# Keeping eight tiles of x in SBUF, loading w_in in four row slabs, and moving the bias and pooling set-up in a streaming encoder layer

## Chip, cores and metric

The kernel runs on all 8 cores of one Trainium2 chip, each with its own prompt sequence and its own four sample streams; the cores don't talk to one another. The metric is the device time of the slowest core in microseconds. Engines are named as in the profile: PE is TensorE, PEld its weight loads, DVE VectorE, ACT ScalarE, POOL GpSimd, SP SyncE; SPq, ACTq and POOLq are their DMA issues. PEclk is TensorE's granted clock: 1.00 is 2.4 GHz, 0.50 is 1.2 GHz, and a number between them is a mean over a stretch that holds both.

## What is computed

One layer for 2048 prompt rows and 64 sample rows of width 1024 for each core:

```python
h = rmsnorm(x);  z = h @ w_in               # q 8x64 | k 2x64 | v 2x64 | u 512
a = sliding-window attention of q, k, v      # window 128 in chunks of 64, T5 bias, per-head sink
m = (trailing means of u over 2/4/8/16 - u) @ w_pool * scale
x = x + rmsnorm(concat(a, m) @ w_out)
x = x + rmsnorm(SwiGLU(rmsnorm(x)))          # w_gate, w_up 1024x2816, w_down 2816x1024
x = x + sigmoid(x @ w_ple_gate) * (p @ w_ple)
```

Outputs are x of prompt and samples, and the last rows of k, v and u.

## The kernel before

**Tiles and stages.** Rows come in 17 tiles t of 128 (tile 16 holds the 64 sample rows); two tiles form a slot s of 256 columns. Stage one is a loop of 41 steps n with 36 attention items (32 chunks of 64 queries, 4 sample streams), four to a slot. Stage two is the feed-forward part in six groups of up to three tiles (`GROUPS`), with 22 chunks c of gate and up (`gate_up`), then `down`, and the last product (`ple_rows`). The first 16 gate and up chunks of group 0 already run in steps 30 to 40 (`GU_AT`).

**Order.** Each engine runs a program written out by hand (`tensor`, `scalar`, `vector`, `gpsimd`, `sync`); engines meet through semaphores. For one step PE does `scores(n)`, `p_times_v(n-3)`, pieces of the next slot's projections (`proj`, `v_rows`), `p_transposes(n-2)`, and by tables (`TR1_AT`, `WO_AT`, `TR2_AT`) transposes of a normalised tile (`norm_transposes`) and `w_out_rows`, of tile 0 in step 6. DVE does `biased_max`, ACT `exps`, DVE `reciprocals`, POOL `normalise` for an item. POOL also makes the rstd values (`rstd`), the four pooling sums of a slot (`window_sum`, k from 0 to 3, each on what the one before it made) and issues every weight load, since these cast to bf16, on one queue. SP issues x loads and stores; ACT the small constants.

**Opening.** w_in (`wA`) is loaded in two column halves on POOL's queue: 0 to 639 (q and k) at once, and 640 to 1279 (v and u) once the first half and the bias rows have landed. x tiles 2 and 3 wait for the first half, tiles 4 to 6 for the second (SP). The relative bias goes through DRAM: table times one-hot, `rsb`, `rb_dram`, then `Hk` as overlapping rows, one piece of 192 values for each row and pair of heads, then two products with `j2` into PSUM and copies to `bias`. PE then runs scores of item 0, the transposes of tiles 2 and 3, and, once the second half is there, v and u of slot 0, before item 1. POOL does pooling sums of slot 0 in steps 1 and 2 and issues `wo` (w_out) in step 1.

**x and its copies.** x is loaded twice: for the norm into a ring of three (`xn`), and for the residual into a ring of two (`xr`), where `mix_residual` adds the mixer's output (it waits for `ld_xr`). `x1_store` writes the sum to `sc_x` in DRAM; the load of tile t+2 into `xr` waits for the store of tile t. `x1_load` reads it back for the second norm. The two `w_out_rows` banks are free only when `mix_residual` has read them.

**Gate and up weights.** Blocks 0 to 3 (512 columns, `wg0..3`, `wu0..3`) are issued by POOL in steps 4, 8, 12, 16; block 4 in step 31, since it lies where stage one's tensors were, and `w_down` in three parts in steps 34, 38 and at the end of stage one.

## Time and profile before

| | us |
|---|---|
| median of 3 runs (lowest, highest) | 816.42 (816.13, 817.04) |
| the profiled run, slowest core (core 4) | 818.43 |
| its span, first to last instruction | 816.6 |
| spans of the 8 cores | 807.3 to 816.6 |
| PE busy | 766.3 (94%) |
| DVE, ACT, POOL busy | 343.6, 288.2, 211.7 |
| DMA: packets, MB, mean rate | 71182, 89.54, 110 GB/s |

The profile is of one execution, on its slowest core unless another is named. A busy share is a mean over stages that are bound by different things, so it says little by itself: what counts is the stretch in which TensorE idles or runs at the lower clock, and what it waited for there. Matmuls overlap by their pipeline, so starts are more telling than durations. A DMA's time to landing runs from its issue to its semaphore and includes what stands before it in its queue.

### The profile page before, as it was taken

The numbers are of one execution on the slowest core, as the hardware profiler recorded it, in microseconds if no ns is written. First come the engines' busy times: TensorE is split into PE (matmuls) and PEld (weight loads), VectorE is DVE, ScalarE is ACT, GpSimd is POOL, SyncE is SP. The second block draws the span as 40 slices with busy tenths as digits, with TensorE's granted clock in tenths as the row PEclk, the third lists the DMA queues.
The fourth block names the chain that finished last, engine by engine and source line by source line (L and its number), as shares of the span: only waits on it lengthen the run. The fifth ranks groups of instructions, "written<-read, shape, count | busy, mean of one in ns | idle before, by whom it ended". The sixth has DMA issues, their size and how long they took to land.

```text
span 816.6 us, 12922 instructions; the slowest of 8 cores (807.3 to 816.6 us)
## 1 busy us (share of the span) xinstructions
PE 766.3 (94%) x4972; PEld 462.1 (57%) x5020; DVE 343.6 (42%) x750; ACT 288.2 (35%) x736; POOL 211.7 (26%) x278
## 2 busy tenths in 40 slices
PE   2789999899899999999999999999999999999997
PEld 1567777565555554555545555455554775466643
DVE  3383777776765431513224223322323333332125
ACT  1374778677552231223312222122311232222133
POOL 1274777556631122300320003200120003200010
PEclk9787999999999999999999999999999999999999
DMA  8999699944259798922440223202340035222001
GB/s 158 179 211 200 126 215 234 199 136 146 100 125 192 170 163 199 172 49 81 126 108 16 71 71 105 68 17 71 80 124 0 18 97 127 46 64 56 1 2 64
DMA packets 71182, 89.54 MB, mean 110 GB/s; under 512 B 36488, under 2 KB 52746, under 8 KB 71121
## 3 DMA queue, kind: packets, MB, share of 16 engines
q0 software_dynamic: 22800, 32.02, 24.9%
q1 hardware_dynamic: 47313, 56.04, 23.4%
q10 hardware_dynamic: 1008, 0.65, 0.4%
q8 instruction: 40, 0.66, 0.3%
q14 instruction: 21, 0.17, 0.1%
HBM read 89.01 MB, written 17.66 MB: 131 GB/s over the span
## 4 chain that ended last, share of the span: by engine, by line
PE 67%; DMA 2%; DVE 2%; issue 1%; POOL 1%; ACT 1%; SPq 0%; ACTq 0%; DVEq 0%; POOLq 0%
PE PS L612 19%; PE PS L589 17%; PE PS L596 17%; PE PS L687 6%; PE PS L571 2%; PE PS L677 1%; DMA pT<-pbf 1%; DMA y_p<-xn 1%; DMA xn<-sc_x 1%; POOL hb L1476 0%; DVE PS L1293 0%; ACT sig_x L980 0%; PE PS L661 0%; DVE xn L1297 0%; PE PS L532 0%
## 5 line engine op out<-in xcount | busy, mean ns | idle before, releaser
L589 PE MATMUL PS<-hT,wg 128*128 128x384 bf16 (+2 forms) x1056 | 179.2, 313 | 3.0 <-ACT sg L914 2.4
L596 PE MATMUL PS<-hT,wu 128*128 128x384 bf16 (+2 forms) x1056 | 179.1, 313 | 0.8 <-DVE actT L1247 0.8
L589 PEld LDWEIGHTS PS<-hT,wg 128*128 128x128 bf16 x1056 | 102.2, 98 | 60.5 <-ACT sg L914 3.2
L596 PEld LDWEIGHTS PS<-hT,wu 128*128 128x128 bf16 x1056 | 103.2, 98 | 55.2 <-DVE actT L1247 1.0
L1247 DVE TENSOR_TENSOR actT<-PS,sg 128x384 bf16<-128x384 f32 (+2 forms) x116 | 60.2, 519 | 153.8 <-PE PS L596 142.6
L914 ACT ACTIVATE sg<-PS 128x384 f32<-128x384 f32 (+2 forms) x116 | 53.1, 458 | 147.4 <-PE PS L589 116.6
L438 PE MATMUL PS<-hT,wA 128*128 128x256 bf16 (+1 forms) x576 | 77.7, 293 | 3.8 <-DMA wA<-w_in 3.8
L1420 POOL TENSOR_SCALAR stats<-stats 128x1 f32<-128x1 f32 (+1 forms) x50 | 12.5, 251 | 241.8 <-ACT hb L820 104.6
L1464 POOL TENSOR_TENSOR Pn<-Sb,stats 128x768 bf16<-128x768 f32 (+3 forms) x36 | 47.3, 1315 | 83.6 <-DVE stats L1206 77.9
L438 PEld LDWEIGHTS PS<-hT,wA 128*128 128x128 bf16 x576 | 59.1, 104 | 15.7 <-issue 4.2
L892 ACT ACTIVATE Sb<-Sb,stats 128x193 f32<-128x193 f32 (+3 forms) x132 | 57.6, 444 | 21.6 <-DVE stats L1192 20.6
L612 PE MATMUL PS<-wd_b,actT 128*128 128x512 bf16 (+1 forms) x264 | 63.2, 379 | 0.4
L612 PE MATMUL PS<-wd_c,actT 128*128 128x512 bf16 (+1 forms) x271 | 63.4, 379 | 0.1
L1491 POOL DMA_DIRECT2D pbf<-p_p x16 | 9.0, 565 | 202.2 <-DMA pT<-pbf 202.2
L1256 DVE SCALAR_TENSOR_TENSOR PS<-PS,stats,gb 128x1024 f32<-128x1024 f32 x16 | 20.7, 1292 | 90.8 <-POOL stats L1423 90.6
L687 PE MATMUL PS<-wpg,x2T 128*128 128x512 bf16 x256 | 57.9, 379 | 0.0
L820 ACT ACTIVATE hb<-xn 128x1024 bf16<-128x1024 f32 (+1 forms) x34 | 35.8, 1053 | 38.5 <-DMA xn<-sc_x 25.5
L612 PE MATMUL PS<-wd_a,actT 128*128 128x512 bf16 (+1 forms) x197 | 48.1, 379 | 0.5 <-issue 0.2
L924 ACT ACTIVATE x2b<-PS 128x1024 bf16<-128x1024 f32 x14 | 14.3, 1024 | 94.4 <-PE PS L612 82.4
L1293 DVE SCALAR_TENSOR_TENSOR PS<-sig_x,PS 128x1024 f32<-128x1024 f32 x14 | 17.2, 1229 | 68.6 <-ACT sig_x L980 68.6
L612 PEld LDWEIGHTS PS<-wd_b,actT 128*128 128x128 bf16 (+1 forms) x272 | 26.8, 99 | 31.9
L612 PEld LDWEIGHTS PS<-wd_c,actT 128*128 128x128 bf16 (+1 forms) x272 | 26.8, 98 | 31.9
(170 smaller groups left out, 944.7 us busy)
## 6 DMA issues: line engine op xcount, KB each, us to landing
xn<-x_p SPq DMA_DIRECT2D x16, 512.0 KB, 7.0
xr<-x_p SPq DMA_DIRECT2D x16, 512.0 KB, 6.0
sc_x<-xr SPq DMA_DIRECT2D x16, 512.0 KB, 7.4
xn<-sc_x SPq DMA_DIRECT2D x16, 512.0 KB, 4.0
xn<-sc_x POOLq DMA_DIRECT2D x11, 512.0 KB, 4.6
y_p<-xn SPq DMA_DIRECT2D x11, 512.0 KB, 2.6
wg<-w_gate POOLq DMA_DIRECT2D x4, 1024.0 KB, 17.6
wu<-w_up POOLq DMA_DIRECT2D x4, 1024.0 KB, 23.8
```

The lines of the kernel that those rows point to most:

```text
L438: m = pe.matmul(PF[bank][:, j * n:(j + 1) * n], wA[:, k, wc:wc + 128], hT[s % 2][:, k, 0:n], start=(k == 0), stop=(k == 7))
L589: m = pe.matmul(PF[gbank][:, 0:n], wg[blk][:, k, cc:cc + 128], hT2[:, k, 0:n], start=(k == 0), stop=(k == 7))
L596: m = pe.matmul(PF[ubank][:, 0:n], wu[blk][:, k, cc:cc + 128], hT2[:, k, 0:n], start=(k == 0), stop=(k == 7))
L612: m = pe.matmul(PF[bank + hf][0:rows, :], actT[:, c, j * 128:j * 128 + rows], wd(c)[:, hf * 512:(hf + 1) * 512], start=(c == 0), stop=(c = ...
L687: m = pe.matmul(PF[4 + hf][0:rows, :], x2T[:, k, 0:rows], wpg[:, k, hf * 512:(hf + 1) * 512], start=(k == 0), stop=(k == 7))
L820: act.activation(out=hb[n % 2][0:rows, :], in_=src[0:rows, :], func=AF.Square, scale=1.0 / 32.0, accum_out=stats[0:rows, c:c + 1]).then_in ...
L892: act.activation(out=Sb[a % 2][:, pi, 0:1 + nk], in_=Sb[a % 2][:, pi, 0:1 + nk], func=AF.Exp, bias=stats[:, c0 + pi:c0 + pi + 1], scale=1. ...
L914: act.activation(out=sg[:, 0:GN[g]], in_=PF[b][:, 0:GN[g]], func=AF.Silu).then_inc(a_sg, 1)
L1247: dve.tensor_tensor(out=actT[:, c, 0:n], in0=PF[P.bank(uk)][:, 0:n], in1=sg[:, 0:n], op=ALU.mult).then_inc(d_act, 1)
L1256: dve.scalar_tensor_tensor(out=pq[0:rows, :], in0=pq[0:rows, :], scalar=stats[0:rows, c + 4:c + 5], in1=gb[0:rows, :], op0=ALU.mult, op1=A ...
L1293: dve.scalar_tensor_tensor(out=PQ[3][0:rows, :], in0=sig(t)[0:rows, :], scalar=1.0, in1=PQ[3][0:rows, :], op0=ALU.add, op1=ALU.mult).then_ ...
L1464: pool.tensor_tensor(out=Pn[a % 2][:, 0:np_, k0:k0 + nk], in0=Sb[a % 2][:, 0:np_, 1:1 + nk], in1=stats[:, c0 + 8:c0 + 8 + np_].unsqueeze(2 ...
```

## The change

- w_in is loaded in four slabs of 256 rows (all 1280 columns), issued one behind the other on POOL. PE works on slot 0 slab by slab (`first_slot`): after each it adds that slab's part of all 9 column chunks and of v of both tiles into five banks, which are full after the fourth. The transposes of tiles 2 and 3 stand between slabs 1 and 2, the two bias products between 2 and 3. x tiles 2 and 3 wait for nothing; tiles 4 to 6 for the last slab.
- `Hk` is read in runs of 960 values for each of 128 rows (the columns of the table are put in another order, and `j2` with it). The sample bias has a semaphore of its own and its product moves into step 0, the copy into step 1; the sinks' product moves ahead of the projections. Only the sink columns of the score banks are zeroed, not whole banks.
- x tiles 0 to 7 get their own buffers `xe`, in the room of `wg2`, `wg3`, `wu2`, `wu3`; norm, residual add and store all use them, and tiles 0 to 2 are read in place for the second norm. `xr` loads begin with tile 8. Blocks 0 and 1 of gate and up are issued in steps 6 and 13, block 2 in 24, behind the stores of tiles 4 to 7, block 3 in 28, behind the stores of tiles 0 to 3 and the second norm of tile 2.
- Pooling sum 0 of slot 0 is in step 0, sums 1 and 2 in step 1, sum 3 in step 2. The rstd of tile 5 is ahead of `normalise` in step 3. The load of `Vsc` moves from step 1 to 20. The second norm's steps for tiles 0 to 2 are one or two earlier.

```diff
+    xe = [nc.alloc_sbuf_tensor_at("xe%d" % t, [128, 1024], F32, offset=16512 + (24576, 24576 + 32768, 16384, 16384 + 32768)[t // 2] + 4096 * (t % 2)) for t in range(8)]
...
-    SQ2_AT, HB2_AT, TR2_AT = {24: 0, 26: 1, 28: 2}, {25: 0, 27: 1, 29: 2}, {26: 0, 28: 1, 30: 2}
+    SQ2_AT, HB2_AT, TR2_AT = {23: 0, 25: 1, 26: 2}, {24: 0, 26: 1, 27: 2}, {25: 0, 27: 1, 28: 2}
...
-    X1_SP = (0, 1, 2, 4, 5)
+    X1_SP = (4, 5)
...
+        def x_rows(t):
+
+            return xe[t] if t < 8 else xn[t % 3]
+
+        def x1_rows(t):
+
+            return xe[t] if t < 8 else xr[t % 2]
+
+        def x1_stored(t):
+
+            return (st_xe[t], 16) if t < 8 else (st_x1[t % 2], 16 * ((t - 8) // 2 + 1))
...
+            def first_slot(kp):
+
+                pe.wait_ge(ld_wA[kp], 16)
+                for z in ZG[0]:
+                    bank = P.bank(("z", 0, z))
+                    for j, oc in enumerate(z):
+                        wc = (oc if oc < 5 else oc + 1) * 128
+                        for k in (2 * kp, 2 * kp + 1):
+                            m = pe.matmul(PF[bank][:, j * 256:(j + 1) * 256], wA[:, k, wc:wc + 128], hT[0][:, k, 0:256], start=(k == 0 and j == 0),
+                                          stop=(k == 7 and j == len(z) - 1))
+                    if kp == 3:
+                        m.then_inc(full[bank], 1)
+                for t in range(2):
+                    for k in (2 * kp, 2 * kp + 1):
+                        m = pe.matmul(PF[2][:, t * 128:(t + 1) * 128], hT[0][:, k, t * 128:(t + 1) * 128], wA[:, k, 640:768], start=(k == 0 and t == 0),
+                                      stop=(k == 7 and t == 1))
+                if kp == 3:
+                    m.then_inc(full[2], 1)
+
             def v_rows(t):
...
+            norm_weights(0, 0)
...
+            take_first_slot()
+            first_slot(0)
+            first_slot(1)
+            norm_transposes("n1", 2, 0)
+            norm_transposes("n1", 3, 1)
+            first_slot(2)
...
-            bank = next(ring)
-            for s, v in P.take(("sinks",), bank, (d_bias, 4)):
-                pe.wait_ge(s, v)
-            pe.wait_ge(ld_sink, 48)
-            pe.matmul(PF[bank][:, 0:5], sel[0:10, :], snk[0:10, 0:5], start=True, stop=True)
-            pe.matmul(PF[bank][:, 5:149], j2[:, 1, :], Hks[:], start=True, stop=True).then_inc(full[bank], 1)
+                pe.matmul(PF[bank][:, 0:384], j2[:, 0, :], Hk[:, pi:pi + 2, 0:192], start=True, stop=True).then_inc(full[bank], 1)
+            first_slot(3)
...
+                if n == 0:
+                    bank = next(ring)
+                    for sm, v in P.take(("hks",), bank, (d_bias, 3)):
+                        pe.wait_ge(sm, v)
+                    pe.wait_ge(ld_hks, 16)
...
-                if n == 0:
-                    norm_transposes("n1", 2, next(ring))
-                    norm_transposes("n1", 3, next(ring))
-                    v_rows(0)
-                    v_rows(1)
-                    for z in z_of(0, 5, 7):
-                        proj(0, z)
...
-                act.dma_start(out=Hk[hh * 64:(hh + 1) * 64, :, :], in_=bass.AP(tensor=rb_dram.tensor, offset=hh * 256, ap=[[1, 64], [512, 4], [1, 192]])).then_inc(ld_hk, 16)
-            act.dma_start(out=Hks[:], in_=bass.AP(tensor=rb_dram.tensor, offset=48, ap=[[256, 8], [1, 16], [1, 144]])).then_inc(ld_hk, 16)
+                act.dma_start(out=Hk[hh * 64:(hh + 1) * 64, :, :].rearrange("q j t -> q (j t)")[:, 0:960], in_=bass.AP(tensor=rb_dram.tensor, offset=hh * 1024, ap=[[1, 64], [1, 960]])).then_inc(ld_hk, 16)
+            act.dma_start(out=Hks[:], in_=bass.AP(tensor=rb_dram.tensor, offset=48, ap=[[256, 8], [1, 16], [1, 144]])).then_inc(ld_hks, 16)
+            for t in range(2, 4):
+                row_squares("n1", t)
...
-                dve.wait_ge(ld_xr[t % 2], 16 * (t // 2 + 1))
+                if t >= 8:
+                    dve.wait_ge(ld_xr[t % 2], 16 * ((t - 8) // 2 + 1))
...
-            pool.dma_start(out=wA[:, :, 0:640], in_=w_in_v[:, :, 0:640]).then_inc(ld_wA[0], 16)
+            for kp in range(4):
+                pool.dma_start(out=wA[:, 2 * kp:2 * kp + 2, :], in_=w_in_v[:, 2 * kp:2 * kp + 2, :]).then_inc(ld_wA[kp], 16)
             pool.wait_ge(g_half, 1)
-            for t in range(2):
-                rstd("n1", t)
-            pool.wait_ge(ld_wA[0], 16)
-            pool.wait_ge(ld_hk, 48)
-            pool.dma_start(out=wA[:, :, 640:1280], in_=w_in_v[:, :, 640:1280]).then_inc(ld_wA[1], 16)
-            for t in range(2, 4):
+            for t in range(4):
                 rstd("n1", t)
             pool.dma_start(out=ckb[:], in_=ck.rearrange("b k c -> k b c")).then_inc(ld_ck, 16)
             for n in range(STEPS):
                 i, cc = n // 4, n % 4
-                if cc == 1 and n in HB1_AT and n > 1:
+                if (cc == 1 and n > 1 or n == 3) and n in HB1_AT:
                     rstd("n1", HB1_AT[n])
                 if 0 <= n - 1 < NITEM:
                     normalise(n - 1)
-                if cc != 1 and n in HB1_AT:
+                if not (cc == 1 and n > 1 or n == 3) and n in HB1_AT:
                     rstd("n1", HB1_AT[n])
                 if n - 1 in WO_AT:
                     rstd("mp", WO_AT[n - 1])
-                if n == 0:
-                    rstd("n1", HB1_AT[1])
                 if n in HB2_AT:
                     rstd("n2", HB2_AT[n])
                 if n == 1:
                     pool.dma_start(out=wo[:], in_=w_out.rearrange("(k p) c -> p k c", p=128)).then_inc(ld_wo, 16)
+                if n == 20:
                     pool.dma_start(out=Vsc[:], in_=cv.rearrange("b k c -> k b c")).then_inc(ld_vsc, 16)
-                part = cc - 1 if i == 0 else cc
-                if i < 8 and part in (0, 1):
+                if n < 3:
+                    for k in ((0,), (1, 2), (3,))[n]:
+                        window_sum((0, 0), k)
+                elif i < 8 and cc in (0, 1):
                     for w in WINDOWS[i]:
-                        for k in ((0, 1), (2, 3))[part]:
+                        for k in ((0, 1), (2, 3))[cc]:
                             window_sum(w, k)
-                if n in (4, 8, 12, 16):
-                    load_gate_up(n // 4 - 1)
+                if n in (6, 13):
+                    load_gate_up((n - 6) // 7)
+                if n == 24:
+                    for t in range(4, 8):
+                        pool.wait_ge(*x1_stored(t))
+                    load_gate_up(2)
+                if n == 28:
+                    for t in range(4):
+                        pool.wait_ge(*x1_stored(t))
+                    pool.wait_ge(*hb_done(19))
+                    load_gate_up(3)
                 if n == 31:
                     x1_load(3)
                     full_of(("ust",))
...
                     if t < 16 and t + 1 not in X1_SP:
                         x1_load(t + 1)
                     if t == 5:
-                        pool.wait_ge(st_x1[1], 16 * 8)
+                        pool.wait_ge(*x1_stored(15))
                         pool.dma_start(out=wpg[:], in_=w_pg.rearrange("(k p) c -> p k c", p=128)).then_inc(ld_wpg, 16)
                         pool.dma_start(out=wpe[:], in_=w_ple.rearrange("(k p) c -> p k c", p=128)).then_inc(ld_wpe, 16)
                         p_load(0)
...
 
         def sync(sp):
             def xn_load(t):
-                if t >= 3:
-                    sp.wait_ge(*hb_done(t - 3))
+                if t >= 7:
+                    sp.wait_ge(*hb_done(t - 3 if t >= 11 else t - 5))
                 src = x_p[t * 128:(t + 1) * 128, :] if t < 16 else x_s[:, :]
-                sp.dma_start(out=xn[t % 3][0:rows_of(t), :], in_=src).then_inc(ld_xn[t % 3], 16)
+                sp.dma_start(out=x_rows(t)[0:rows_of(t), :], in_=src).then_inc(ld_xe[t] if t < 8 else ld_xn[t % 3], 16)
 
             def xr_load(t):
-                if t >= 2:
-                    sp.wait_ge(st_x1[t % 2], 16 * (t // 2))
+                if t >= 10:
+                    sp.wait_ge(*x1_stored(t - 2))
                 src = x_p[t * 128:(t + 1) * 128, :] if t < 16 else x_s[:, :]
                 sp.dma_start(out=xr[t % 2][0:rows_of(t), :], in_=src).then_inc(ld_xr[t % 2], 16)
 
             def x1_store(t):
                 sp.wait_ge(d_x1, 2 * (t + 1))
-                sp.dma_start(out=sc_x[t, 0:rows_of(t), :], in_=xr[t % 2][0:rows_of(t), :]).then_inc(st_x1[t % 2], 16)
+                sp.dma_start(out=sc_x[t, 0:rows_of(t), :], in_=x1_rows(t)[0:rows_of(t), :]).then_inc(*((st_xe[t], 16) if t < 8 else (st_x1[t % 2], 16)))
 
             def x1_load(t):
 
-                sp.wait_ge(*hb_done(16 + t if t > 0 else 15))
-                sp.wait_ge(st_x1[t % 2], 16 * (t // 2 + 1))
+                sp.wait_ge(*hb_done(16 + t))
+                sp.wait_ge(*x1_stored(t))
                 sp.dma_start(out=xn[0][0:rows_of(t), :], in_=sc_x[t, 0:rows_of(t), :]).then_inc(ld_x1, 16)
 
             def xs_load(t):
                 if t >= 3:
                     sp.wait_ge(st_y[t % 3], 16 * (t // 3))
-                sp.wait_ge(st_x1[t % 2], 16 * (9 if t == 2 else t // 2 + 1))
+                sp.wait_ge(*x1_stored(t))
+                if t == 2:
+                    sp.wait_ge(*x1_stored(16))
                 sp.dma_start(out=xs2[t % 3][0:rows_of(t), :], in_=sc_x[t, 0:rows_of(t), :]).then_inc(ld_xs[t % 3], 16)
 
             def norm_transposes(t):
...
             sp.dma_start(out=identf[:], in_=c_ident[:, :]).then_inc(ld_identf, 16)
             xn_load(1)
             sp.dma_start(out=invc[:], in_=c_invc[:, :]).then_inc(ld_invc, 16)
-            sp.wait_ge(ld_wA[0], 16)
             xn_load(2)
             xn_load(3)
-            sp.wait_ge(ld_wA[1], 16)
+            sp.wait_ge(ld_wA[3], 16)
             xn_load(4)
             xn_load(5)
             xn_load(6)
             sp.dma_start(out=wplf[:], in_=w_pool.rearrange("g d e -> d g e")).then_inc(ld_wpl, 16)
             sp.dma_start(out=psb[:], in_=bass.AP(tensor=pool_scale.tensor, offset=0, ap=[[0, 128], [128, 4], [1, 128]])).then_inc(ld_wpl, 16)
             sp.dma_start(out=spx[0:15, :, :], in_=spool.rearrange("b t c -> t b c")).then_inc(ld_spx, 16)
-            xr_load(0)
             sp.dma_start(out=gb[:], in_=bass.AP(tensor=g_mix_post.tensor, offset=0, ap=[[0, 128], [1, 1024]])).then_inc(ld_gb[0], 16)
             sp.wait_ge(d_wpl, 1)
-            xr_load(1)
             for t in range(7, 27):
                 if t <= 16:
                     xn_load(t)
-                if t == 20:
-                    x1_load(1)
-                if t == 21:
-                    x1_load(2)
                 if 0 <= t - 10 <= 16:
                     x1_store(t - 10)
-                if t == 18:
-                    x1_load(0)
-                if 2 <= t - 8 <= 16:
+                if t in (14, 15):
+                    xr_load(t - 6)
+                if 10 <= t - 8 <= 16:
                     xr_load(t - 8)
                 if t == 21:
                     sp.wait_ge(a_v, 17)
```

## Rows read from the trace of the kernel before

**Rows 1.** Spans and mean granted clock of the cores.
```profile
core 1: 815.3 us, clock 0.986
...
core 4: 816.6 us, clock 0.984
```

**Rows 2.** Waits of TensorE, 0 to 60 us: total, times, longest.
```profile
PE PS L451 <- DMA wA<-w_in: 3.0, 1, 3.0
PE PS L421 <- ACT hb L829: 2.5, 2, 2.3
...
PE PS L507 <- ACT aT L898: 0.8, 1, 0.8
```

**Rows 3.** The same on core 4, 60 to 240 us, then on core 1, all.
```profile
PE PS L571 <- DVE xr L1139: 3.6, 1, 3.6
...
PE PS L571 <- DVE xr L1139: 2.3, 1, 2.3
```

**Rows 4.** Timeline of TensorE: start, us, line, operation, count [idle before].
```profile
34.19 1.87 PE L451 MATMUL PS<-wA,hT 128*128 128x128 bf16 x16 [2.99 <-DMA wA<-w_in]
35.85 5.57 PE L438 MATMUL PS<-hT,wA 128*128 128x256 bf16 x32
41.35 0.29 PE L489 MATMUL PS<-kT,qT 64*128 64x128 bf16 x4
...
59.46 0.51 PE L489 MATMUL PS<-kT,qT 64*128 64x192 bf16 x4
...
73.93 0.34 PE L489 MATMUL PS<-kT,qT 64*128 64x192 bf16 x4
...
76.63 0.81 PE L571 MATMUL PS<-wo,aT 128*128 128x512 bf16 x3
```

**Rows 5.** Windows: busy (count) by engine, then PEclk, DMA share, GB/s.
```profile
0.00:10.00 10.00, 2.13 (x6) 1.09 (x6) 1.94 (x7) 3.58 (x5) 2.51 (x11) 1.00 0.73 158
...
10.00:20.00 10.00, 3.54 (x24) 2.61 (x25) 5.27 (x7) 0.00 (x0) 1.14 (x2) 1.00 0.92 156
...
38.00:39.00 1.00, 1.00 (x6) 0.72 (x5) 0.00 (x0) 0.13 (x1) 0.00 (x0) 0.50 0.94 234
...
60.00:70.00 10.00, 9.98 (x67) 8.66 (x68) 2.67 (x13) 1.57 (x5) 7.91 (x9) 0.67 1.09 228
```

**Rows 6.** DMA issues in 0:20, 20:40, 40:70: count, KB, us to landing.
```profile
wA<-w_in POOLq DMA_DIRECT2D x1, 1280.0 KB, 17.0
...
wA<-w_in POOLq DMA_DIRECT2D x1, 1280.0 KB, 13.3
...
wo<-w_out POOLq DMA_DIRECT2D x1, 2048.0 KB, 25.5
...
wg<-w_gate POOLq DMA_DIRECT2D x1, 1024.0 KB, 14.0
wu<-w_up POOLq DMA_DIRECT2D x1, 1024.0 KB, 20.9
```

**Rows 7.** Timeline of POOL around items 0 and 1.
```profile
42.88 0.99 POOL L1521 DMA_DIRECT2D wo<-w_out  x1
...
44.64 2.01 POOL L1451 TENSOR_TENSOR winA<-uT 128x1080 f32<-128x1080 f32 x1
```

**Rows 8.** DMA issues in 100:160, load queue in 160:240 (packets, MB, share).
```profile
xr<-x_p SPq DMA_DIRECT2D x4, 512.0 KB, 8.3
...
sc_x<-xr SPq DMA_DIRECT2D x4, 512.0 KB, 11.5
...
q0 software_dynamic: 547, 1.01, 7.3%
```

**Rows 9.** Timeline of TensorE on core 1, its first w_out.
```profile
72.94 1.03 PE L571 MATMUL PS<-wo,aT 128*128 128x512 bf16 x4
```

**Rows 10.** Chain of waits at w_down; DMA issues in 240:320.
```profile
309.47 10.74 PE PS L612 x49
...
wd_c<-w_down POOLq DMA_DIRECT2D x1, 2048.0 KB, 24.4
```

More of the change, by code:

```diff
@@ L366, in build_program @@
         ld_wd = [sem("ld_wd%d" % i) for i in range(3)]
+        ld_xe = [sem("ld_xe%d" % t) for t in range(8)]; st_xe = [sem("st_xe%d" % t) for t in range(8)]
         ld_xn = [sem("ld_xn%d" % i) for i in range(3)]
@@ L439, in proj, with take_first_slot @@
                 m.then_inc(full[bank], 1)
+            def take_first_slot():
+                for z in ZG[0]:
+                    bank = next(ring)
+                    done = (a_qk, N_qk[0, z[-1] if z != (1, 2) else 1, 0]) if z[0] < 5 else (d_u, N_u[0, z[0], 0])
+                    for sm, v in P.take(("z", 0, z), bank, done):
+                        pe.wait_ge(sm, v)
+                P.take(("v", 0), 2, (a_v, 2))
+                P.place["v", 1] = P.place["v", 0]
+                pe.wait_ge(d_hT["n1"], 2)
+            def first_slot(kp):
+                pe.wait_ge(ld_wA[kp], 16)
+                for z in ZG[0]:
+                    bank = P.bank(("z", 0, z))
[12 more added lines that the diff above has]
+                    m.then_inc(full[2], 1)
             def v_rows(t):
@@ L1316, in vector @@
                 dve.tensor_copy(out=bias[:, pi:pi + 2, 1:193], in_=PF[P.bank(("bias", pi))][:, 0:384].rearrange("p (a t) -> p a t", a=2)).then_inc(d_bias, 1)
-            full_of(("sinks",))
-            dve.tensor_copy(out=bias[:, :, 0:1], in_=PF[P.bank(("sinks",))][:, 0:4].unsqueeze(2)).then_inc(d_bias, 1)
-            dve.tensor_copy(out=bias_s[:], in_=PF[P.bank(("sinks",))][:, 4:149]).then_inc(d_bias, 1)
-            dve.wait_ge(d_bias, 4)
+            dve.wait_ge(d_bias, 2)
+            for kv in range(2):
+                dve.memset(S4[:, kv, :, 0:1], 0.0).then_inc(d_zero, 1)
+            dve.wait_ge(d_snk, 2)
             for n in range(STEPS):
```

94 lines of the change are left out of this document (53 added, 41 removed).

## The prediction

> **What bounds the kernel now.** I read the spans of the cores first: the slowest decides, and its 816.6 us of span [rows 1] belong to a profiled run of 818.4 us, so 1.8 us lie around the span; that run is 2.0 above the median of 816.42. Then the waits of TensorE. It is busy 94% of the span, so three things can shorten it: less idle time, less time at the lower of its two clock levels, fewer instructions. The change removes next to no matmul. The long waits are nearly all in the first 60 us, for w_in (3.0) and for the normalised rows of a tile (2.5, of which 2.3 for tile 5) [rows 2]; one is far behind, 3.6 us at w_out, for a residual add that itself waits for the second load of x [rows 3]. The timeline of TensorE dates the opening [rows 4]: the right half of w_in lets it go at 34.19, items proper begin with the scores of item 1 at 41.35, item 5 begins at 59.46, item 6 at 73.93, w_out of tile 0 at 76.63. The windows show the clock [rows 5]: 0.50 of full (1.2 GHz) at 38 us, after an idle piece, and a mean of 0.67 over 60 to 70, again after an idle piece. So item 5, 14.5 us long, is mostly slow clock. The DMA engines are full from 10 us on [rows 5]. Behind 80 us the kernel is TensorE's own work.
>
> **Part 1, w_in in four slabs.** Before, the second half takes 13.3 us from issue and lands at 34.1 [rows 4, 6], so it was issued at 20.8, behind the first (17.0) and the bias rows. Now all four are issued at once (four issues of 1 us on POOL, ahead of its first wait: the statistics of tiles 0 and 1 lose nothing). The bytes are the same, and so are those of x tiles 0 to 3 and the bias rows that share the engines. The share was 0.73 and 0.92 in the first two windows [rows 5]: 2.7 + 0.8 us unused, of which I leave 2.0 to the start, where nothing can move yet. That gives 1.5 us, and ckb (0.1 MB, some 0.5 us) now stands behind the slabs: the last slab at 32. Bounds 30 (the windows behind 20 may hold gaps too) and 35 (x tiles 2 and 3 run ahead, and slabs cost more than halves). On the price of being cut up: wg and wu of a block, 1 MB each, are issued 1 us apart and land 14.0 and 20.9 us after issue, so 7.9 us apart with other traffic beside [rows 6], in line with 13.3 for 1.28 MB; a transfer that stands in the queue shows no start-up of its own. The Trainium skill, "DMA: Bandwidth & Descriptors", section "Anatomy of one DMA — SWDGE (gpsimd) path", speaks against slabs: about 2 us fixed for each transfer. By it two more would add 4 us and the last slab would land at 36, all else equal; the spacing of wg and wu does not bear that out.
>
> Three slabs' matmuls are done under the loads. Behind the last stand 18 matmuls of 256 columns and 4 of 128. TensorE has idled before them, so I take the low clock: 32 such matmuls took 5.57 us [rows 4] while the clock was 0.50 for most of it [rows 5], which is 18 at 0.213 and 14 at half of that; so 18 x 0.213 + 4 x 0.107 = 4.3. Scores of item 0 at 32 + 4.3 + 0.4 (the last copy) = 36.7, item 1 some 1.2 behind, once VectorE has read the banks: **37.9 against 41.35** (bounds 34 and 41). The copies of q and k are spread as banks fill. The bias rows, in 128 pieces instead of 512, are wanted only ahead of slab 3: nothing, as the load of it covers them; zeroing 4 columns of PSUM instead of 1024: nothing.
>
> **Part 2, pooling sums in items 0 to 2.** POOL did two of four sums in each of items 1 and 2; the first takes 2.01 us [rows 7], the next two 1.5 and 1.1. Now the first is in item 0, two are in item 1, the last in item 2, and tile 5's rstd goes ahead of normalise(2). Queued behind: normalise(0) waits for the first sum, which begins behind VectorE's maximum and u copies, 2.9 after scores(0): the sum ends 4.9 after, normalise(0) 5.6 after, tile 4's rstd 6.4 after, so w_out's weights are issued at 43.1, and the sums of 2.6 end at 46.7, 8.8 us behind item 1's start; before they ended at 48.2 [rows 7], 6.9 behind. So normalise(1) comes 1.9 later relative to its item; TensorE has 4.4 + 4.4 us of projections ahead of its users, and isn't held. The gain is tile 5's wait, 2.3. Items 1 to 5 took 18.1 us, with 3.3 of idle pieces [rows 2]: bounds a gain of 3.3 and a loss of 1.9. Item 5 at 37.9 + 18.1 − 2.3 = **53.7**. The extra copy and matmul of the sample bias hide in items 0 and 1.
>
> **Part 3, item 5 and the clock.** At full clock its work is some 8.3 us: its pieces at the slow level are about 12 us long. With less idle time ahead, less of it is slow: I take 10.5 (bounds 8.3 and 14.5). Item 6 at 64.2, w_out of tile 0 a further 2.7: 66.9.
>
> **Part 4, what is late next: w_out's weights.** Issued at 42.88 [rows 7], landed 25.5 later at 68.4 [rows 6], 8 us ahead of use. The issue stays at 43.1. Two tiles of the second load of x go from this stretch, tiles 7 to 10 are asked for earlier. I take 23.5: 66.6 (bounds 64 and 69). Both arrive near **66.8: w_out starts 9.8 us earlier on core 4**.
>
> **Part 5, x once.** Eight loads of 0.5 MB and three of the written rows disappear. wg and wu of blocks 2 and 3 move from items 12 and 16 to 24 and 28, as x lies in their place. The wait of 3.6 us [rows 3] was bought by the chain store, load, add under full DMA; tile 7 no longer loads: −3.6. The load queue was nearly empty in 160 to 240 (7.3% [rows 8]); now two blocks stand in it. A block takes 15.8 us alone (2 x 7.9), 24 with other traffic; issued near 177 and 205, landed 200 and 229, used (chunks 8 and 12) behind 245: hidden. Block 4 comes 6 us later for it, the last part of w_down perhaps 4. That part is used 18 us into w_down's matmuls, at 309.47 + 18 = 327.5, and landed 24.4 us after an issue at 296.4, at 320.8 [rows 10]: it had 6.7 us to spare and keeps 3; if not, it costs up to 5. x tiles 10 to 16 meet these blocks: 0 to 3.6 us, as that wait; I take 0, for they start with two tiles in hand. POOL's issues in items 24 and 28, 1.9 us each, have normalise queued behind them, whose users come later still: 0, up to 1. The norms of tiles 0 to 2, one or two items earlier, may gain up to 1.
>
> **Sum.** Core 4: 816.6 − 9.8 − 3.6 = 803.2. But core 1 starts w_out at 72.94 [rows 9] and the landing binds it too: 815.3 − 6.1 − 2.3 (its own residual wait) = 806.9. The slowest core decides: 806.9, + 1.8 = 808.7 for a profiled run, − 2.0 for the median, and rounded: **806.5**.
>
> **The rivals.** (1) Less: the last slab lands as late as the old half (34 to 35), the slow clock stays in item 5, w_out's weights land at 69, or the idle time ahead of them brings the slow level for some us more. w_out starts at 70 to 72 and core 1 gains 3.2 to 5.2 in all: 811 to 815. For it: full DMA in all windows. (2) More: w_out's weights are no bound and no stretch is slow; w_out at 62 to 64 on all cores: 798 to 802. Against it: the 25.5 us. (3) Slower: blocks 2 and 3 share a stretch with x loads, stores, block 4 and w_down. Two tiles need a store (11.5) and a load (8.3), 19.8 us when DMA is full [rows 8], and TensorE takes 22.6 for them; w_down's last part has 6.7 us. I work out a backlog of 6 us on the load queue at item 31; from 22 on, w_down and the adds stop TensorE for more than the opening gives back: 818 to 825. (4) The opening isn't shorter: tiles 2 and 3's transposes and the bias matmuls, now ahead of slabs 2 and 3 in TensorE's queue, hold them, or all slabs finish together: 815 to 818.
>
> **How the numbers follow.** Forecast 802 to 811: 0.60. Rival 1: 0.17. Rival 2: 0.07. Rival 4: 0.08, most of it within 0.2%. Rival 3: 0.08. A measurement of this kernel can tell some 0.2% (1.6 us) from no change. Faster 0.86, same 0.06, slower 0.08. The range 798 to 816 leaves out rival 3 and the end of rival 4.
>
> **What would show it.** The last slab's matmuls from 32, in 4.3 us; scores of item 1 near 38; w_out's first matmul at 66 to 67, waiting for its weights or just not; a granted clock near 1.00 in item 5; no wait on the residual add near 145; none at chunks 8, 12, 16 or in w_down. It is wrong if the last slab comes after 35, or if a wait for wg, wu, wd or x of over 2 us stands behind item 24.

## The result and the profile after

The changed kernel takes 810.89 us (median of 7 runs), the kernel before 817.13 beside it: ratio 0.993 [0.991, 0.995], the brackets being the 95% interval. A second measurement gave 0.991 [0.988, 0.994]. The forecast was 806.5: of 9.9 us forecast, 6.2 came. In some runs one die is over 10% slower at a lower granted clock (one of 933.46 among the seven of the kernel before), and the ratios leave these out. Medians of the kernel before lie between 817.1 and 820.3 in the measurements below, so kernels are compared by their ratio to the kernel before measured beside them, and by the dates of their stages.

The profiled run took 814.87 and was the longest of the seven. Its spans, to be held against [rows 1]:

```profile
core 1: 806.4 us, clock 0.993
...
core 3: 813.1 us, clock 0.984
core 4: 807.8 us, clock 0.991
```

The forecast for core 1 was 806.9 and for core 4 803.2. The slowest core is neither but core 3, so one core misleads. The table gives the start of items 1, 5 and 6, of the first w_out product and of the first w_down product, read from TensorE's timeline on each core, as the median of the eight. The last column is the median of what follows the first w_down product on each core, up to the end of its span. Each run has one such trace.

| kernel | item 1 | item 5 | item 6 | w_out | w_down | rest |
|---|---|---|---|---|---|---|
| before | 40.8 | 58.9 | 72.1 | 74.7 | 305.1 | 507.6 |
| after | 35.3 | 54.2 | 68.7 | 71.5 | 298.8 | 508.2 |
| two slabs | 38.3 | 57.3 | 71.8 | 74.4 | 303.1 | 508.6 |
| x once only | 40.1 | 57.8 | 71.9 | 74.4 | 301.5 | 507.2 |
| sums back | 35.4 | 54.7 | 70.0 | 72.6 | 299.8 | 507.7 |
| cache of 60 rows | 35.1 | 54.0 | 63.3 | 66.8 | 294.1 | 510.3 |
| the same in the kernel before | 41.2 | 59.0 | 67.7 | 70.9 | 301.2 | 509.4 |
| cache of 60 rows, length restored | 34.9 | 53.9 | 63.5 | 66.7 | 294.3 | 507.7 |

After against before: −5.5 at item 1, +0.8 over items 1 to 4, +1.3 in item 5, −3.1 between w_out and w_down; −6.3 at w_down, and nothing more behind it (the rest is 0.6 longer). The timeline of TensorE on core 3 of the changed kernel, to be held against [rows 4]:

```profile
26.61 4.02 PE L473 MATMUL PS<-hT,wA 128*128 128x256 bf16 x18 [2.38 <-DMA wA<-w_in]
...
30.85 2.39 PE L763 MATMUL PS<-Hk,j 128*128 128x384 f32 x4
33.08 2.13 PE L473 MATMUL PS<-hT,wA 128*128 128x256 bf16 x18
...
36.37 0.29 PE L530 MATMUL PS<-kT,qT 64*128 64x128 bf16 x4 [0.33 <-DVE Sb L1248]
...
44.82 0.61 PE L436 MATMUL PS<-ident,hb 128*128 128x128 bf16 x8 [2.49 <-ACT hb L877]
...
52.29 0.61 PE L436 MATMUL PS<-ident,hb 128*128 128x128 bf16 x8
...
55.33 0.35 PE L530 MATMUL PS<-kT,qT 64*128 64x192 bf16 x4 [0.74 <-DVE stats L1244]
...
61.16 5.06 PE L589 MATMUL PS<-identf,spx 15*128 15x15 f32 x32
...
66.55 3.62 PE L451 MATMUL PS<-hT,wA 128*128 128x256 bf16 x16
...
70.61 0.34 PE L530 MATMUL PS<-kT,qT 64*128 64x192 bf16 x4
...
73.24 1.03 PE L612 MATMUL PS<-wo,aT 128*128 128x512 bf16 x4
```

The last slab's 18 products (33.08) begin without a wait, behind the bias products. Tile 5's transposes (52.29) no longer wait here (0.7 us on core 4), but those of tile 4 (44.82) do, 2.49. Item 5, from 55.33 to 70.61, is still long. Its windows (columns as in [rows 5]):

```profile
60.00:62.00 2.00, 2.00 (x23) 1.83 (x21) 0.69 (x1) 0.66 (x2) 2.00 (x3) 1.00 1.08 294
62.00:64.00 2.00, 2.00 (x17) 2.00 (x17) 0.00 (x0) 0.00 (x0) 1.37 (x2) 0.83 0.93 321
64.00:66.00 2.00, 2.00 (x11) 2.00 (x10) 0.00 (x0) 0.00 (x0) 0.00 (x0) 0.50 0.37 147
66.00:68.00 2.00, 2.00 (x13) 1.57 (x13) 1.07 (x3) 1.20 (x4) 0.00 (x0) 0.50 0.00 0
```

TensorE is busy without a gap, and yet the clock falls from 1.00 to 0.50 (1.2 GHz) inside 62 to 64, in the middle of 32 passes of 15 rows and 15 columns each, the sample cache's transposes (16 float32 products, which the trace shows as two passes each). On seven cores of eight it falls within or right behind these passes. Core 0 is the exception:

```profile
58.80 3.74 PE L589 MATMUL PS<-identf,spx 15*128 15x15 f32 x32
```

```profile
62.00:64.00 2.00, 2.00 (x21) 1.84 (x21) 1.08 (x3) 1.10 (x4) 0.47 (x1) 1.00 0.84 296
```

There the same passes keep the clock at 1.00, and item 5 takes 10.7 us instead of the 13.9 to 15.4 of the others. Waits of TensorE on core 3 behind 60 us, against [rows 3]:

```profile
PE PS L548 <- ACT aT L947: 3.4, 5, 1.7
...
PE PS L612 <- DVE xr L1189: 0.2, 1, 0.2
```

The residual wait, 3.6 on core 4 before, is 0.2 here. The page's transfers, against [rows 6] and the table of before:

```profile
DMA packets 68221, 83.86 MB, mean 103 GB/s; under 512 B 36344, under 2 KB 50042, under 8 KB 68161
...
wg<-w_gate POOLq DMA_DIRECT2D x4, 1024.0 KB, 13.1
wu<-w_up POOLq DMA_DIRECT2D x4, 1024.0 KB, 19.0
```

### The profile page after: what moved, and what is told of

Same layout as the page of the kernel before. It is cut to its first block, busy times and chain, and to the rows that moved or that the text cites. A ratio compares the mean times of both kernels' runs of the same rounds, so it can differ in the third digit from the quotient of the medians.

```text
span 813.1 us, 12960 instructions; the slowest of 8 cores (802.9 to 813.1 us)
## 1 busy us (share of the span) xinstructions
PE 771.6 (95%) x5020; PEld 462.8 (57%) x5020; DVE 341.8 (42%) x751; ACT 288.0 (35%) x736; POOL 212.5 (26%) x280
## 4 chain that ended last, share of the span: by engine, by line
PE 63%; DMA 5%; DVE 2%; POOL 2%; issue 1%; ACT 1%; SPq 0%; ACTq 0%; POOLq 0%; DVEq 0%
PE PS L630 17%; PE PS L637 17%; PE PS L653 17%; PE PS L728 6%; DMA xn<-sc_x 3%; PE PS L612 3%; PE PS L718 2%; POOL hb L1534 1%; DMA hT<-hb 1%; DMA y_p<-xn 1%; DMA pT<-pbf 0%; DVE PS L1345 0%; ACT hb L868 0%; POOL stats L1481 0%; DMA x2T<-x2b 0%
## 5 line engine op out<-in xcount | busy, mean ns | idle before, releaser
L451 PE MATMUL PS<-hT,wA 128*128 128x256 bf16 (+1 forms) x504 | 66.7, 288 | 0.0
L451 PEld LDWEIGHTS PS<-hT,wA 128*128 128x128 bf16 x504 | 50.8, 102 | 9.2 <-issue 0.2
L653 PE MATMUL PS<-wd_a,actT 128*128 128x512 bf16 (+1 forms) x204 | 50.9, 387 | 0.0
L653 PEld LDWEIGHTS PS<-wd_c,actT 128*128 128x128 bf16 (+1 forms) x272 | 26.8, 99 | 31.9
L728 PEld LDWEIGHTS PS<-wpg,x2T 128*128 128x128 bf16 x256 | 24.9, 98 | 30.9 <-DMA x2T<-x2b 1.2
```

Of the source, the lines that this page charges most:

```text
L451: m = pe.matmul(PF[bank][:, j * n:(j + 1) * n], wA[:, k, wc:wc + 128], hT[s % 2][:, k, 0:n], start=(k == 0), stop=(k == 7))
L653: m = pe.matmul(PF[bank + hf][0:rows, :], actT[:, c, j * 128:j * 128 + rows], wd(c)[:, hf * 512:(hf + 1) * 512], start=(c == 0), stop=(c = ...
L728: m = pe.matmul(PF[4 + hf][0:rows, :], x2T[:, k, 0:rows], wpg[:, k, hf * 512:(hf + 1) * 512], start=(k == 0), stop=(k == 7))
```

## The experiments

**Two slabs.** The changed kernel with w_in in two slabs of 512 rows: half the transfers, twice the products behind the last.

```diff
-for kp in range(4):
-    pool.dma_start(out=wA[:, 2 * kp:2 * kp + 2, :], in_=w_in_v[:, 2 * kp:2 * kp + 2, :])
+for kp in range(2):
+    pool.dma_start(out=wA[:, 4 * kp:4 * kp + 4, :], in_=w_in_v[:, 4 * kp:4 * kp + 4, :])
```

> The changed kernel, with w_in in two row slabs of 512 rows instead of four of 256, tiles 2 and 3 and the bias products between them. If a transfer more costs nothing in a full queue (theory), the last slab lands at the same time, 33 or a little before, and TensorE has 36 matmuls of 256 columns and 8 of 128 behind it instead of 18 and 4, so item 1 starts 2.2 (high clock) to 5 us (low) later than now (35.3), at 37.5 to 40, and the time is 812 to 815. If each transfer costs some 2 us of its own (rival), the last slab lands about 4 us earlier, and item 1 starts at 34 to 36, time 809 to 811.

Measured: ratio 0.995 [0.993, 0.998], item 1 at 38.3, 3.0 later. TensorE on core 3:

```profile
21.88 6.61 PE L473 MATMUL PS<-hT,wA 128*128 128x256 bf16 x36 [8.02 <-DMA wA<-w_in]
...
32.58 4.09 PE L473 MATMUL PS<-hT,wA 128*128 128x256 bf16 x36
```

On this core the second of two slabs landed 29.6 us after its issue, the last of four 27.0 after one that came 1.4 us later: 31.9 against 30.6. At the median of the cores it is 31.9 against 31.5. So two more transfers cost nothing that can be seen. The Trainium skill ("DMA: Bandwidth & Descriptors", section "Anatomy of one DMA — SWDGE (gpsimd) path") gives a fixed cost of about 2 us for each transfer; an estimate by that figure would have made four slabs the later by 4 us, and these landings do not show it. What slabs buy is that 18 products stand behind the last instead of 36 (2.13 against 4.09 us).

**x once only.** The kernel before with nothing but the x part of the change (tiles 0 to 7 kept, gate and up blocks 2 and 3 issued in items 24 and 28).

```diff
-if n in (4, 8, 12, 16):
-    load_gate_up(n // 4 - 1)
+if n in (6, 13):
+    load_gate_up((n - 6) // 7)
...
-dve.wait_ge(ld_xr[t % 2], 16 * (t // 2 + 1))
+if t >= 8:
+    dve.wait_ge(ld_xr[t % 2], 16 * ((t - 8) // 2 + 1))
```

> The kernel before, with only the part on x: tiles 0 to 7 loaded once and kept, blocks 0 and 1 of gate and up in items 6 and 13, 2 and 3 in 24 and 28, second norms of tiles 0 to 2 earlier. Opening (w_in in column halves, bias rows, pooling sums) as before. Theory: item 1 starts as before (about 41), w_out of tile 0 as before (median of the cores 74.7); the waits for the residual add near 150 (2 to 3.6 us on three cores) are gone, no wait for wg, wu or w_down takes their place, the first gate matmul comes 1.5 to 3.5 us earlier. Time 813.5 to 815.5, that is 2 to 3.5 below before. Rival, that the opening alone carries the gain: 816.5 to 817.5; rival, that the loads moved to items 24 and 28 stop something: over 818.

Measured: ratio 0.996 [0.994, 0.999]. w_out is at 74.4, w_down begins 3.6 earlier. Waits for aT on core 4, 60 to 310 us, in the kernel before and then here:

```profile
PE PS L507 <- ACT aT L898: 5.3, 6, 1.7
```

```profile
PE PS L521 <- ACT aT L915: 3.4, 5, 1.7
```

Core 4 no longer waits for the residual add, where it waited 3.6 [rows 3]; on the other cores this wait is 0.4 at most. The kernel before has it on three cores only, 2.0 to 3.6. So this part is worth 3.6 us at w_down: the residual wait on the cores that had it, and 1.9 of aT waits on core 4. That the aT waits go because the second norms of tiles 0 to 2 come earlier is likely, but no run moves the norms alone. Nothing waits for the moved blocks. The opening was not run alone; in the changed kernel w_out starts 2.9 us earlier than here and w_down 2.7.

**Sums back.** The changed kernel with the pooling sums of slot 0 in items 1 and 2 again.

```diff
-if n < 3:
-    for k in ((0,), (1, 2), (3,))[n]:
-        window_sum((0, 0), k)
-elif i < 8 and cc in (0, 1):
+part = cc - 1 if i == 0 else cc
+if i < 8 and part in (0, 1):
```

> The changed kernel, with only the pooling sums of slot 0 put back to items 1 and 2 (two in each). In the changed kernel the first sum, 38.08 to 40.06 on POOL, lies over a VectorE copy of 4 columns that starts at 38.39 and takes 1.70 us where the like copy one item earlier took 0.17; the maximum of item 1, the exponentials and tile 4's normalised rows come that much later, and TensorE waits 2.5 us for them. Theory: without a sum there that copy takes about 0.2 again, the wait for tile 4 falls from 2.5 to about 1, item 5 starts 16.5 to 18 us behind item 1 instead of 18.9, and the time falls by 0 to 2 us against the changed kernel (810.9), as later sums may cover the rest. Rival, that the sums in item 0 were worth it: item 5 starts 20 us or more behind item 1 and the time is 812 to 813.

Measured: ratio 0.994 [0.991, 0.996]; items 1 to 5 take 19.3 us, with the sums placed 18.9. VectorE in the changed kernel and then with the sums back, core 3:

```profile
35.77 0.17 DVE L1247 COPY Sb<-bias 128x4 f32<-128x4 f32 x1 [1.79 <-PE PS L530]
...
38.39 1.70 DVE L1247 COPY Sb<-bias 128x4 f32<-128x4 f32 x1
```

```profile
34.72 0.17 DVE L1247 COPY Sb<-bias 128x4 f32<-128x4 f32 x1 [2.53 <-PE PS L530]
...
37.34 0.15 DVE L1247 COPY Sb<-bias 128x4 f32<-128x4 f32 x1
```

and GpSimd in the changed kernel:

```profile
38.08 1.98 POOL L1509 TENSOR_TENSOR winA<-uT 128x1080 f32<-128x1080 f32 x1 [14.21 <-DVE uT L1198]
```

The copy of 4 columns in item 1 took 1.70 us and ended with the sum beside it (40.09 and 40.06); with the sum elsewhere it took 0.15. What tile 5's norm wins, the maximum of item 1 loses: from there exps, normalise and tile 4's norm are late. With the sums back, tile 4's transposes wait 1.2 us and tile 5's 1.4 on core 3, instead of 2.5 and none. The Trainium skill ("SBUF — State Buffer", section "SBUF: two separate sides") has a pair of ports that VectorE and GpSimd share as an exclusive lock: an instruction that uses them, a float32 copy from SBUF to SBUF among them, has them to its end, and the other engine is blocked. These rows agree.

The placement isn't the whole of it: with the sums back, items 1 to 5 still take 1.2 us more than in the kernel before (18.1). TensorE's idle time in them, at the median of the cores, was 3.7 us before, 4.0 after and 5.0 with the sums back. What in the new opening lengthens it was not separated.

**Runs of 192.** The changed kernel with the bias rows in runs of 192 values again.

```diff
-act.dma_start(out=Hk[...].rearrange("q j t -> q (j t)")[:, 0:960], in_=bass.AP(..., ap=[[1, 64], [1, 960]]))
+act.dma_start(out=Hk[hh * 64:(hh + 1) * 64, :, 0:192], in_=bass.AP(..., ap=[[1, 64], [256, 4], [1, 192]]))
```

> The changed kernel with one part undone: the bias rows are read in runs of 192 values again instead of runs of 960. Theory (they land long before the bias products, which are held by TensorE's own order): about 380 packets more on ScalarE's queue, bias products at the same time within 0.5 us, time as the changed kernel's (ratio to before 0.993). Rival (shorter runs hold the slabs or land late): the bias products begin later and item 1 starts over 1 us later than 35.3 at the median of the cores.

Measured: ratio 0.994 [0.991, 0.996], 1008 packets on that queue instead of 624, item 1 at 36.4 instead of 35.3 (35.4 in the second measurement). The time doesn't tell them apart; the 1 us at item 1 is as large as the spread between runs, and whether it is real stays open.

**Cache of 60 rows.** The suspicion from the windows was the sample cache's small products. They are merged: four streams of 15 rows are loaded as one block, and 4 products of 60 columns take the place of 16 of 15.

```diff
-for b in range(4):
-    for gi in range(4):
-        m = pe.matmul(PF[bank][:, b * 64 + gi * 16:b * 64 + gi * 16 + 15], spx[0:15, b, gi * 128:(gi + 1) * 128], identf[0:15, 0:15], ...)
+for gi in range(4):
+    m = pe.matmul(PF[bank][:, gi * 64:gi * 64 + 60], spx[0:60, 0, gi * 128:(gi + 1) * 128], identf[0:60, 0:60], ...)
```

> The changed kernel, with the pooling state of the sample streams laid into SBUF as 60 rows and turned by 4 products of 60 columns (8 passes in f32) instead of 16 products of 15 columns (32 passes), in the same place, item 5. Theory: the clock falls to 0.50 at 63.7 us, in the middle of those 32 small matmuls, though TensorE has been without a gap since 57, so it is their small load that brings the lower level. Then with 8 passes the granted clock stays at 1.00 from 61 on, item 5 lasts 9 to 11 us instead of 13.9 (median of the cores), and the time is 805 to 807 against 810.9. Rival, that the idle pieces of 54 to 57 bring both slow stretches: the clock still falls at 63 to 64, item 5 is shorter only by the passes left out (24 at 0.16, some 3.8 us less 0), so 11 to 12 us, and the 10 us behind 61 show a mean clock under 0.8.

Measured: ratio 0.990 [0.987, 0.994]. Item 5 lasts 9.3 us instead of 14.5, w_out starts at 66.8, w_down 4.7 earlier. Core 3, timeline and windows:

```profile
58.91 1.10 PE L588 MATMUL PS<-identf,spx 60*128 60x60 f32 x8
...
60.17 1.91 PE L451 MATMUL PS<-hT,wA 128*128 128x256 bf16 x16
...
62.46 0.34 PE L530 MATMUL PS<-kT,qT 64*128 64x192 bf16 x4
```

```profile
58.00:60.00 2.00, 2.00 (x22) 1.79 (x21) 0.69 (x1) 0.66 (x2) 1.83 (x4) 1.00 1.05 260
60.00:62.00 2.00, 2.00 (x23) 1.82 (x23) 1.96 (x3) 1.63 (x6) 1.95 (x2) 1.00 1.01 312
62.00:64.00 2.00, 2.00 (x25) 1.56 (x23) 1.44 (x9) 2.00 (x6) 1.78 (x2) 1.00 0.82 273
```

The clock stays at 1.00; the 16 products behind take 1.91 us where they took 3.62. On none of the eight cores does it fall within the passes or right behind them. But the clock isn't the whole gain: at 1.00 the 32 passes take 3.74 us (core 0 of the changed kernel) and the 8 take 1.10, so 2.6 of the 5.2 us by which item 5 is shorter are passes left out, and about as much is the clock. Now w_out's rows are the bound on the core where they land last, core 0:

```profile
PE PS L611 <- DMA wo<-w_out: 2.6, 1, 2.6
```

But of 4.7 us at w_down, the end sees 2.6: the rest is 2.1 longer (last column of the table).

**The same in the kernel before.** The kernel before with this one edit.

> The kernel before with one edit: the 15-row pieces of the sample cache are loaded as one block of 60 rows and multiplied in 4 products of 60 columns in place of 16 of 15, in item 5. Theory (these small products bring the slow clock of item 5, whatever stands ahead of it): the low clock of 67.3 to 75.5 on the slower cores goes, item 5 lasts 9 to 10.5 us instead of 13.4 and the first product of w_out comes 3 to 4.5 us earlier than before's 74.7 (median of the cores), unless w_out's rows, on their way until 71 to 73, hold it: time 0.3 to 0.6% shorter. Rival (the slow clock of item 5 comes from the idle pieces ahead of it, which the change shortened): the low clock stays, w_out at 74 to 75, ratio 1.000.

Measured: w_out 3.8 earlier, as the theory has it (again 2.6 of it are passes left out), but the ratio is 1.000 [0.998, 1.002]. The low clock in these products was a cost of the kernel before too, and freeing it there brings nothing at the end: the slowest cores, 6 and 7, which had no residual wait before, now have one of 3.2 and 2.1 us, and the rest is 1.8 longer. Core 6:

```profile
PE PS L570 <- DVE xr L1138: 3.2, 1, 3.2
```

**Four times the products.** The changed kernel with the 4 products of 60 columns made four times over, measured twice, the second time beside the changed kernel itself.

```diff
+for _ in range(4):
     for gi in range(4):
         m = pe.matmul(PF[bank][:, gi * 64:gi * 64 + 60], ...)
```

> The changed kernel with the sample cache as one block of 60 rows, but its 4 products made four times over (the same result each time), so TensorE has as many products as in the changed kernel (16), each of 60 columns. Theory (it is how little each of the 15-column products does that lets the clock fall, not how many there are): the clock stays at 1.00 through them, they take 4 times 1.1 = 4.4 us, and w_out comes 3 us later than with the products made once (69 to 71 at the median of the cores). Rival (the count of products or the 5 us in which nothing else runs lets it fall): the clock falls within or right behind them as in the changed kernel, at 62 to 65, and w_out is at 72 to 74.

> The changed kernel with the sample cache as one block of 60 rows and its 4 products made four times over, so that TensorE's program has as many products as in the changed kernel; one look at it gave 808.85 and a wait of 0 to 1.3 us near 690, where the same with the products made once has 2.0 to 2.8 on all eight cores and gains 4.6 us by the first product of w_down but almost nothing at the end. Theory (the late wait goes with the length of TensorE's program and takes the gain away; here it is absent): ratio to before 0.988 to 0.990, and 0.3 to 0.5% under the changed kernel beside it. Rival (the one look was luck): the late waits are 2 to 2.8 here too and the ratio is 0.991 to 0.993, within 0.2% of the changed kernel.

> The changed kernel once more, as the measure for the two beside it. Expected: ratio to before 0.993, as in the first measurement; last products of the attention's opening as before: w_out begins at 71 to 72 at the median of the cores, and the wait for the last row block's norm near 690 is 0 to 2.6 us.

Measured: 808.85 in a single run; then ratio 0.988 [0.984, 0.992], beside 0.991 [0.988, 0.994] for the changed kernel. w_out starts at 68.8 and 70.3. Core 3 of the second measurement:

```profile
60.96 3.78 PE L589 MATMUL PS<-identf,spx 60*128 60x60 f32 x32
```

The 32 passes take 3.78 us at 1.00, as long as the 32 narrow ones (3.74). In the first the clock held on seven cores of eight, in the second on six; it fell on cores 1 and 4, where w_out began at 72.4. In the next kernel, with the same products, it held on five. So with 32 passes of 60 columns it held on 18 cores of 24, and with 32 of 15 on one of 16 (both measurements of the changed kernel): number and time of the passes are alike, and what differs is their size, 60 rows and columns instead of 15. Wider ones mostly keep the clock, but not surely. 0.3% between the two kernels is inside the intervals.

**w_out's load earlier.** With the 60 rows, the load of w_out issued on GpSimd in step 0, as soon as the bias products have read its region; then the same behind the first pooling sum, on the version with four times the products.

```diff
-if n == 1:
+if n == 0:
+    full_of(("bias", 2))
     pool.dma_start(out=wo[:], ...)
```

> The changed kernel with the sample cache as one block of 60 rows (that alone: 810.2) and the load of w_out issued on GpSimd in step 0, ahead of the first pooling sum, as soon as the bias products have read the region it lies in (about 34, where it was 41.6). Theory (with the slow clock gone, w_out's rows are what ends last on the cores where they land at 66 to 69): they land at 56 to 60, the wait of 2.6 us at the first w_out product on core 0 goes, and w_out starts at 64 to 66 (median) where it was 66.8: 0.5 to 2 us off the time, 808 to 810 where the load's own issue costs 1 us of GpSimd at a place where it waits anyway. Rival (the load collides with rows that items 1 to 4 need, or the start of w_out is set by the attention chain alone): w_out at 66.5 to 67, same time within 0.1% of the version without the early load.

> As the kernel with 60 rows and four times the products, and the load of w_out issued right behind GpSimd's first pooling sum (38.5) in place of behind its first normalisation and norm (41.6). Issued at 32 it had crowded the loads of w_pool and pool_scale (22 us on their way where they took 9) and VectorE then waited 7.2 us. Theory (at 38.5 those loads are 4 to 5 us on their way and need 4 more): they land 1 to 4 us later than the 43 of before, still ahead of 50, where VectorE wants them, so nothing waits, and w_out's rows land 2 to 3 us earlier: 0 to 0.2% faster than the kernel beside it, since few cores wait for them. Rival (it crowds them all the same): VectorE waits for pool_scale at 49 to 52 on some cores and the time is 0.1 to 0.5% longer than the kernel beside it.

Measured: 0.999 [0.997, 1.000] for the first, 0.8% worse than without. Core 1: TensorE's wait, then VectorE's:

```profile
58.33 0.61 PE L514 MATMUL PS<-dT,wpl 128*128 128x256 bf16 x2 [5.42 <-DVE dT L1226]
```

```profile
56.18 0.69 DVE L1413 TENSOR_TENSOR wpl<-wplf,psb 128x512 bf16<-128x512 f32 x1 [7.18 <-DMA psb<-pool_scale]
```

pool_scale's 0.25 MB, issued at 33.9 right behind w_out's 2 MB (32.1), took 22.2 us to land; in the changed kernel it takes 9.3 on that core. Behind the first sum the load harms nothing (0.989 [0.986, 0.993]) and gains nothing beside 0.988.

**Length restored.** All three kernels whose TensorE program is 12 products shorter (60 rows, the same in the kernel before, w_out's load in step 0) had a wait of 1.8 to 2.8 us near 690, on all 24 cores, for the norm of the last tile, behind its load from DRAM; the runs with the full length had 0 to 2.6, median 1.1. To test that, 12 products of 5 columns were added in the opening, where TensorE waits for w_in.

```diff
+for _ in range(12):
+    pe.matmul(PF[bank][:, 0:5], sel[0:10, :], snk[0:10, 0:5], start=True, stop=True)
 pe.matmul(PF[bank][:, 0:5], sel[0:10, :], snk[0:10, 0:5], start=True, stop=True).then_inc(full[bank], 1)
```

> The changed kernel with the sample cache as one block of 60 rows and its 4 products made once, and 12 products of 5 columns more in the opening (the one that adds the sinks, repeated), where TensorE waits for the slabs anyway: its program has the changed kernel's length again. Theory (the wait of 2.0 to 2.8 us near 690, which stands on all eight cores with the short program and the slow products behind it, goes with the program's length): it is 0 to 1.8 here, w_out begins at 66 to 68 at the median of the cores, and the time is the lowest of all: ratio to before 0.984 to 0.988, 806 to 809. Rival (the wait comes from reaching the last groups sooner or at another phase of the loads): it stands at 2.0 to 2.8 on nearly all cores and the ratio is that of the version with the short program, 0.990.

Measured: 807.28 us, ratio 0.987 [0.984, 0.990], the fastest of all; the changed kernel's intervals are [0.991, 0.995] and [0.988, 0.994], so it very likely beats that one too. The wait is 0 to 1.7. TensorE on core 5, with the short program and then with the length restored:

```profile
684.55 0.39 PE L436 MATMUL PS<-ident,hb 64*128 64x64 bf16 x8 [2.74 <-POOL hb L1533]
684.88 2.55 PE L652 MATMUL PS<-wd_a,actT 128*128 128x512 bf16 x6
687.23 2.53 PE L652 MATMUL PS<-wd_b,actT 128*128 128x512 bf16 x8
```

```profile
682.69 0.39 PE L436 MATMUL PS<-ident,hb 64*128 64x64 bf16 x8 [0.97 <-POOL hb L1535]
683.01 1.47 PE L652 MATMUL PS<-wd_a,actT 128*128 128x512 bf16 x6
684.32 1.89 PE L652 MATMUL PS<-wd_b,actT 128*128 128x512 bf16 x8
```

1.8 us more of waiting brought 1.7 of slower products behind it. The load before that norm, issued at 673.3 in the one and 673.2 in the other, landed 7.0 and 5.2 us later; on the eight cores 6.3 to 7.1 and 4.3 to 6.0. That it goes with the program's length is shown: the length was restored at two places, here and by the products made four times, and both times the wait fell (to 0 to 1.8 us). Why is not shown. One packet of 16 KB on the instruction queue q8 does divide the two groups. Transfers of core 5 while the load is on its way, 673.5 to 680 with the short program, then 673 to 680 with the length restored, where q8 has none:

```profile
q8 instruction: 1, 0.02, 0.9%
...
xn<-sc_x POOLq DMA_DIRECT2D x1, 256.0 KB, 7.0
```

```profile
xn<-sc_x POOLq DMA_DIRECT2D x1, 256.0 KB, 5.2
```

On all 24 cores with a short program such a packet starts 0.8 to 2.7 us after the load's issue, and the load takes 6.1 to 7.1 us; on all 88 with the full length it starts between 1.5 before and 0.2 after, and the load takes 3.9 to 6.9. That makes the packet a candidate for the cause, but no run moves it alone, and it doesn't explain the slow loads with the full length. Core 3 of the changed kernel is one of these: its load took 6.9 and its wait was 2.6, the main reason why that core is the slowest.

## Why the prediction was right, and where not

The kernel got faster by about the right amount and in the parts named, but that the total came so near is in part luck. 810.9 lies at the very edge of the range 802 to 811, w_out started where rival 1 has it, and misses of both signs stand in the sum.

**What bounds it.** The reading held: idle time and low clock of the opening, and one residual wait. What it missed is that the low clock of item 5 had a cause of its own. It took the low clock of 60 to 70 for the effect of an idle piece, but in that window of [rows 5] TensorE is busy for 9.98 of 10 us; the last idle pieces ahead of it on that core end at 56.3 and 57.6, and between 64 and 66 the clock is back at 1.00.

**Part 1.** Slabs at no price: held (two slabs). "The last slab at 32": 31.5 on core 4, 30.6 to 31.8 on the eight. "TensorE has idled before them, so I take the low clock", 4.3 us: the mis-sized term. In the changed order the bias products and slab 2's stand ahead, so TensorE idled 1.0 us at most: 2.13 us, all at the higher level. Item 1 at 34.8 on core 4, not 37.9; 3.1 of gain not forecast.

**Part 2.** "The gain is tile 5's wait, 2.3": failed. Tile 5's wait fell to 0.7 on core 4 and one of 2.5 for tile 4 came. Items 1 to 5 took 19.0 there, not 15.8; the whole placement is worth 0.4 (sums back). The step reckoned in what order POOL works, not what its sum does to VectorE beside it. That the two misses cancel is luck: item 5 at 53.8, forecast 53.7.

**Part 3.** "With less idle time ahead, less of it is slow: I take 10.5": failed, and it is the miss of the whole. Item 5 took 15.4 on core 4, outside the bounds. The clock falls in the small products, not for the idle pieces ahead: those are still there with the products merged, and the clock holds. Where it held in the changed kernel, on core 0, item 5 took 10.7, so the size was right and the condition for it wrong. Of rival 1 this part came true: the slow clock stayed, w_out at 70 to 72.

**Part 4.** The weights bound no core: on core 4 they landed at 65.0 (forecast 66.6), 7 us ahead of use, and on core 7, where they took longest (28.2), still ahead of it. That they come next is shown by the 60 rows, where core 0 waits 2.6 for them at 68.3.

**Part 5.** −3.6 for the residual wait, hidden blocks: held, no core waits for them. The aT waits gave 1.9 where up to 1 was allowed for the norms. The line drawn for a wrong forecast, over 2 us of waiting for x behind item 24, was touched: on five cores TensorE waits 0.8 to 2.0 near 330 for the adds of group 0, since VectorE has the next group's transposed tile, fed by a load of x, ahead of them. Neither the kernel before nor x once only has such a wait over 0.5 us; what brings it stays open.

**Sum.** Core 4: 803.2 forecast, 807.8 measured, 4.6 over; 5.2 of it stand at w_out (72.0 instead of 66.8). Core 1: 806.9 and 806.4, by luck: w_out started at 70.5 and not at 66.8, and what was lost there came back between w_out and w_down (5.0 us of gain instead of 2.3) and behind (1.5 instead of none). Core 3 ended at 813.1: of its 4.6 us over the usual rest, 3.2 are the late wait (2.6, where 1.1 is usual) and the two groups behind it at the slow level (2.74 and 2.27 us instead of 1.47 and 1.89).

## What to carry to other kernels

A low clock is not always the mark of an idle engine: look at what TensorE runs where the clock falls, and merge tiny products before reordering anything (here that saved the passes and the clock, about 2.6 us each). A transfer moved forward is paid by the small ones behind it, and a step moved on GpSimd by VectorE beside it. A gain won early can be lost in a wait 600 us later, so date the stages on all cores and look at the end too.
